# Three passes of high and low halves for the second convolution output slab and the output projection, with expert places released later

### What does this kernel compute?

```python
def conv_module(a, g, conv_w, conv_b, ln_g, ln_b, w_co, b_co):
    u = a * jax.nn.sigmoid(g)
    u = lax.conv_general_dilated(u, conv_w...) + conv_b
    u = jax.nn.silu(layer_norm(u, ln_g, ln_b))
    return u @ w_co + b_co
...
        merged = jax.nn.sigmoid(gate_a) * y_conv + jax.nn.sigmoid(gate_b) * y_gla
        mix = merged @ w_out[l] + b_out[l]
        x = layer_norm(DEEPNORM_ALPHA * x + mix, ln1_g[l], ln1_b[l])
        ffn = hier_moe(x, ...)          # router, top 2 of 64 experts, silu(x w1) * (x w3) @ w2
        x = layer_norm(DEEPNORM_ALPHA * x + ffn, ln2_g[l], ln2_b[l])
...
    second_block(x, mem, ...)           # four mixers over x, a gated merge and a feed-forward
```

### Which lines change?

The slabs `co1`, `wo0` and `wo1` are computed in three passes. Each is cut into four units. ScalarE copies a unit's high half into the buffers `parts` 12 to 15; VectorE writes the low half over the slab itself, in the ring. The two right-hand operands (the activated convolution and `merged`) get high and low halves as well. ScalarE makes the high halves of the first eight units (`co1`, `wo0`) right after the sigmoids of `gb`, the other four in a loop over the tiles of `merged`. The `parts` buffers lie on expert places 4 and 5, so these are now among the last in `PLACES`, and the `moe_read` counts come later: one after `co0`, two after `co1`, five after the last `wo` group (before: two after `ga1`, two after `co0`, one after `co1`, one after each `wo` slab's last group, one after them).

```diff
+class OutSplit:
+    UNITS = [(slab, i) for slab in ("co1", "wo0", "wo1") for i in range(4)]
+    BUFS = 8
+    FIRST = 4 * len(InSplit.SLABS)
+    def __init__(self, K):
+        self.K = K
+        whole = lambda s: K.parts(s).rearrange("p (k t) -> p k t", k=DT)
+        self.conv, self.merged = (whole(7), whole(6)), (whole(9), whole(8))
+    def columns(self, slab, i):
+        return (slice(0, DT), slice(i * P, i * P + P)) if slab == "co1" else (slice(2 * i, 2 * i + 2), slice(0, 512))
+    def part(self, n, low):
+        slab, i = self.UNITS[n]
+        k, c = self.columns(slab, i)
+        if low:
+            return self.K.ring_parts[self.K.ring1.slot(slab)][:, :].rearrange("p (k n) -> p k n", k=DT)[:, k, c]
+        return self.K.parts(12 + n % self.BUFS // 2, 1024, 1024 * (n % 2)).rearrange("p (k n) -> p k n", n=c.stop - c.start)
+    def high(self, L, n):
+        slab, i = self.UNITS[n]
+        k, c = self.columns(slab, i)
+        src = self.K.slab(self.K.ring1.wait_landed(L.eng, slab))[:, k, c]
+        if n >= self.BUFS:
+            self.K.banks1.wait_full(L.eng, f"co{4 + n - self.BUFS}")
+        L.done(L.eng.activation(self.part(n, 0), src, ACT.Copy), self.K.sem("in_high"))
+    def low(self, L, n):
+        slab, i = self.UNITS[n]
+        k, c = self.columns(slab, i)
+        L.eng.wait_ge(self.K.sem("in_high"), self.FIRST + n + 1)
+        L.done(L.eng.tensor_tensor(self.part(n, 1), self.K.slab(self.K.ring1.slot(slab))[:, k, c],
+                                   self.part(n, 0).bitcast(F32), ALU.subtract), self.K.sem("in_low"))
...
@@ block1_pe
     slab_tiles("ga1", "ga", 4)
-    for i in (0, 1):
-        pe.drain().then_inc(S(f"moe_read{i}"), FREED)
...
-    for s in range(2):
-        pe_slab_tiles(K, pe, B, R, f"co{s}", tiles("co", 4 * s, 4), cu)
-        pe.drain().then_inc(S(f"moe_read{2 + s}"), FREED)
-        if s == 0:
-            pe.drain().then_inc(S("moe_read4"), FREED)
-    m8 = K.tiles(8, DT)
+    pe_slab_tiles(K, pe, B, R, "co0", tiles("co", 0, 4), cu)
+    pe.drain().then_inc(S("moe_read0"), FREED)
+    out = OutSplit(K)
+    pe.wait_ge(S("x_low"), DT + 1)
+    for n in range(4):
+        b = B.take(pe, f"co{4 + n}")
+        out.wait_low(pe, n)
+        for j in range(DT):
+            ins = three_passes(pe, K.psum[:, b, 0:T], [out.part(n, i)[:, j, :] for i in range(2)],
+                               [p[:, j, :] for p in out.conv], j == 0, j == DT - 1)
+        ins.then_inc(B.full[b], 1)
+    R.last_group["co1"] = "co7"
+    for i in (1, 2):
+        pe.drain().then_inc(S(f"moe_read{i}"), FREED)
     for t in range(TT):
         for s in range(2):
-            w = K.slab(R.wait_landed(pe, f"wo{s}"))
             b = B.take(pe, f"wo{t}_{s}")
             for j in range(DT):
+                n = 4 + 4 * s + j // 2
+                if t == 0:
+                    out.wait_low(pe, n)
                 if s == t == 0:
-                    pe.wait_ge(S("merged1"), j + 1)
-                ins = pe.matmul(K.psum[:, b, :], m8[:, j, t * P:(t + 1) * P], w[:, j, :], start=(j == 0),
-                                stop=(j == DT - 1))
+                    pe.wait_ge(S("merged_low"), j + 1)
+                ins = three_passes(pe, K.psum[:, b, :], [p[:, j, t * P:(t + 1) * P] for p in out.merged],
+                                   [out.part(n, i)[:, j % 2, :] for i in range(2)], j == 0, j == DT - 1)
             ins.then_inc(B.full[b], 1)
             if t == TT - 1:
                 R.last_group[f"wo{s}"] = f"wo1_{s}"
-                pe.drain().then_inc(S(f"moe_read{5 + s}"), FREED)
-    pe.drain().then_inc(S("moe_read7"), FREED)
+    for i in range(3, RSLABS):
+        pe.drain().then_inc(S(f"moe_read{i}"), FREED)
@@ block1_act
         evac(f"gb{m}", K.tiles(9, DT)[:, m, :], ACT.Sigmoid, bias=K.v("b_gb", m))
+    out = OutSplit(K)
+    for n in range(8):
+        out.high(L, n)
     act.wait_ge(S("second_in"), 32)
     L.done(act.activation(K.A(6), K.A(10), ACT.Square), S("mem_squares"))
     act.preload_act_table(ACT.Sqrt)
...
+    B.wait_full(act, "go7")
+    L.done(act.activation(out.conv[0], K.tiles(4, DT), ACT.Copy), S("x_high"))
     act_std(K, L, B, "mem_ms", K.A(5, T, 1756), "rms_eps")
+    for m in range(DT):
+        if m >= 4:
+            out.high(L, 4 + m)
+        act.wait_ge(S("merged1"), m + 1)
+        L.done(act.activation(out.merged[0][:, m, :], K.tiles(8, DT)[:, m, :], ACT.Copy), S("merged_high"))
+    act.preload_act_table(ACT.Sqrt)
@@ block1_dve
     for m in (4, 5):
         gate_gla(m)
+    out = OutSplit(K)
+    for n in range(2):
+        out.low(L, n)
...
     for m in (6, 7):
         gate_gla(m)
+    for n in range(2, 4):
+        out.low(L, n)
+    B.wait_read(dve, "mem_ms")
+    dve.wait_ge(S("x_high"), DT + 1)
+    L.done(dve.tensor_tensor(out.conv[1], K.tiles(4, DT), out.conv[0].bitcast(F32), ALU.subtract), S("x_low"))
...
+    def merged_low(m):
+        dve.wait_ge(S("merged_high"), m + 1)
+        L.done(dve.tensor_tensor(out.merged[1][:, m, :], ga[:, m, :], out.merged[0][:, m, :].bitcast(F32), ALU.subtract),
+               S("merged_low"))
     for m in range(DT):
         gate_conv(m)
+        if m:
+            merged_low(m - 1)
+        if m < 4:
+            out.low(L, 4 + m)
+        elif m > 4:
+            out.low(L, 3 + m)
...
+    merged_low(DT - 1)
+    out.low(L, 11)
...
-PLACES = (4, 5, 2, 3, 6, 0, 1, 7)
+PLACES = (2, 3, 6, 4, 5, 0, 1, 7)
```

More of the change, by code:

```diff
@@ L222 @@
                r0=O_R, r1=O_R + 512, ga0=O_GA, ga1=O_GA + 512, gb0=O_GB, gb1=O_GB + 512)
+GLA_CONV = dict(gla_in=1, conv_sum=2, conv_centred=3)
+HGRN_END = dict(att_done=1, end_below=2, keys_end=3)
 class Chip:
@@ L236, in __init__ @@
         self.parts_of = sb("parts", SHARED_COLS, F32R)
-        self.ring = sb("ring", RING2 * SLOT_COLS)
+        with nc.sbuf_tensor("ring", [P, RING2 * SLOT_COLS], F32) as self.ring:
+            pass
+        self.ring_parts = [sb(f"ring_parts{i}", SLOT_COLS, F32R) for i in range(RING2)]
         self.arena = sb("arena", 4 * 2048)
@@ L517, in wait_low @@
         eng.wait_ge(self.K.sem("in_low"), n + 1)
+class OutSplit:
[27 more added lines that the diff above has]
+                                   self.part(n, 0).bitcast(F32), ALU.subtract), self.K.sem("in_low"))
+    def wait_low(self, eng, n):
+        eng.wait_ge(self.K.sem("in_low"), self.FIRST + n + 1)
 def block1_pe(K, pe):
@@ L646, in block1_pe @@
     slab_tiles("ga1", "ga", 4)
-    for i in (0, 1):
-        pe.drain().then_inc(S(f"moe_read{i}"), FREED)
     for s in range(2):
         pe_slab_tiles(K, pe, B, R, f"gb{s}", tiles("gb", 4 * s, 4), x)
-    pe.wait_ge(S("gla_in"), 1)
+    pe.wait_ge(S("gla_conv"), GLA_CONV["gla_in"])
     y = K.tiles(7, DT)
     pe_slab_tiles(K, pe, B, R, "go0", tiles("go", 0, 4), y)
-    pe.wait_ge(S("conv_sum"), 1)
+    pe.wait_ge(S("gla_conv"), GLA_CONV["conv_sum"])
     conv, squares = K.tiles(3, DT), K.tiles(1, DT)
@@ L798, in block1_act @@
     act.preload_act_table(ACT.Sqrt)
-    act.wait_ge(S("conv_centred"), 1)
+    act.wait_ge(S("gla_conv"), GLA_CONV["conv_centred"])
     L.done(act.activation(K.A(1), K.A(3), ACT.Square), S("conv_squares"))
@@ L941, in block1_dve @@
         norm_heads(pair)
-    dve.sem_inc(S("gla_in"), 1)
+    dve.sem_inc(S("gla_conv"), 1)
     some_taps(range(DT), CW * DT)
     dve.wait_ge(taps, CW * DT)
-    dve.sem_inc(S("conv_sum"), 1)
+    dve.sem_inc(S("gla_conv"), 1)
     ga, gb = K.tiles(8, DT), K.tiles(9, DT)
@@ L965, in block1_dve @@
     L.read(dve.tensor_tensor(conv, conv, wide(ps[:, b, 0:T], DT), ALU.subtract), B, "conv_mean")
-    dve.sem_inc(S("conv_centred"), 1)
+    dve.sem_inc(S("gla_conv"), 1)
     for m in (4, 5):
         gate_gla(m)
+    out = OutSplit(K)
+    for n in range(2):
+        out.low(L, n)
     dve_rstd(K, L, B, "conv_var", K.rstd(0))
@@ L1053, in block1_sp @@
     sp.dma_start(moe_views(K).w_router, d["w_router"].rearrange("(k p) n -> p k n", p=P)).then_inc(S("router_in"), 16)
-    sp.wait_ge(S("gla_in"), 1)
+    sp.wait_ge(S("gla_conv"), GLA_CONV["gla_in"])
     K.banks1.wait_full(sp, "ga7")
@@ L1689, in second_pe @@
     gates(3, 0)
-    pe.wait_ge(S("keys_end"), 1)
+    pe.wait_ge(S("hgrn_end"), HGRN_END["keys_end"])
     for t in range(TT):
@@ L1723, in second_pe @@
         scores("ms", h, V.mq, lambda h, r: V.mk[r, h // 2, :])
-    pe.wait_ge(S("att_done"), 1)
+    pe.wait_ge(S("hgrn_end"), HGRN_END["att_done"])
     pe.wait_ge(S("hstate"), NC - 1)
@@ L1900, in second_act @@
     gates(1, 1)
-    act.wait_ge(S("end_below"), 1)
+    act.wait_ge(S("hgrn_end"), HGRN_END["end_below"])
     L.done(act.activation(K.A(4, 1024), K.A(4, 1024), ACT.Exp), S("end_exp"))
-    act.wait_ge(S("keys_end"), 1)
+    act.wait_ge(S("hgrn_end"), HGRN_END["keys_end"])
     L.done(act.activation(K.A(4, 1024), K.A(3, 1024), ACT.Exp), S("start_exp"))
@@ L2151, in second_dve @@
             decay_level(n + 1)
-    dve.sem_inc(S("att_done"), 1)
+    dve.sem_inc(S("hgrn_end"), 1)
```

(4 more changed lines are left out.)

### What does the profiler show before the change?

How to read it: one execution, slowest core, us unless ns; L and a number is a source line. 1 busy time by engine, 2 the same in 40 slices (tenths; PEclk the granted TensorE clock), 3 DMA queues, 4 the chain that set the end, 5 groups by cost and what they waited for, 6 DMA issues and landing times.

```text
span 1782.3 us, 20861 instructions
## 1 busy us (share of the span) xinstructions
PE 1436.0 (81%) x8490; PEld 906.8 (51%) x8490; DVE 592.1 (33%) x1033; ACT 366.0 (21%) x534; POOL 0.7 (0%) x6
## 2 busy tenths in 40 slices
PE   8999999867656665667666656676999999989998
PEld 7789885422212221222122211221888878769997
DVE  5797944211101110011001110111353458444664
ACT  4445120200001010000000100000331341145443
POOL 0000000000000000000000000000000000000000
PEclk9999999988878888888788988888999999989999
DMA  8432555799999999999999999999532312455540
GB/s 356 158 142 96 206 217 229 317 428 428 429 427 428 429 428 429 428 428 429 429 428 429 428 428 429 429 428 405 182 136 95 142 48 102 173 186 189 189 166 24
DMA packets 69376, 530.16 MB, mean 297 GB/s; under 512 B 5682, under 2 KB 7986, under 8 KB 42308
## 3 DMA queue, kind: packets, MB, share of 16 engines
q1 hardware_dynamic: 69316, 529.34, 72.6%
HBM read 528.27 MB, written 1.05 MB: 297 GB/s over the span
## 4 chain that ended last, share of the span: by engine, by line
PE 50%; DMA 45%; DVE 3%; issue 1%; ACT 1%; DVEq 0%; SPq 0%; ACTq 0%
DMA shared<-in_w 30%; PE psum L352 17%; DMA ring<-in_w 14%; PE psum L434 6%; PE psum L435 6%; PE psum L436 6%; PE psum L1193 3%; PE psum L679 2%; PE psum L1217 2%; PE psum L1781 2%; PE psum L538 1%; DVE shared L1987 1%; PE psum L1226 1%; PE psum L1596 1%; PE psum L1612 1%
## 5 line engine op out<-in xcount | busy, mean ns | idle before, releaser
L434 PE MATMUL psum<-parts 128*128 128x256 f32 (+1 forms) x744 | 228.3, 307 | 1.0 <-DVEq L2226 1.0
L435 PE MATMUL psum<-parts 128*128 128x256 f32 (+1 forms) x744 | 227.0, 305 | 0.0
L436 PE MATMUL psum<-parts 128*128 128x256 f32 (+1 forms) x744 | 226.8, 305 | 0.0
L1193 PE MATMUL psum<-shared,arena 128*32 128x512 f32 x1024 | 148.0, 710 | 83.3 <-DMA shared<-in_w 83.3
L1193 PE MATMUL psum<-ring,arena 128*32 128x512 f32 x1024 | 143.7, 695 | 71.5 <-DMA ring<-in_w 71.5
L352 PE MATMUL psum<-arena,ring 128*128 128x256 f32 x896 | 198.2, 382 | 0.4 <-issue 0.4
L352 PEld LDWEIGHTS psum<-arena,ring 128*128 128x128 f32 x896 | 171.0, 192 | 24.8 <-issue 1.6
L1392 DVE TENSOR_TENSOR shared<-shared,psum 128x512 f32<-128x512 f32 x16 | 11.0, 688 | 459.7 <-PE psum L1193 459.7
L434 PEld LDWEIGHTS psum<-parts 128*128 128x128 f32 x744 | 144.1, 194 | 10.4 <-issue 4.9
L436 PEld LDWEIGHTS psum<-parts 128*128 128x128 f32 x744 | 144.0, 194 | 5.4
L435 PEld LDWEIGHTS psum<-parts 128*128 128x128 f32 x744 | 144.0, 194 | 5.4
(11 more groups left out here) (249 smaller groups left out, 1357.4 us busy)
## 6 DMA issues: line engine op xcount, KB each, us to landing
shared<-in_w SPq DMA_DIRECT2D x96, 2048.0 KB, 35.5
ring<-in_w SPq DMA_DIRECT2D x96, 2048.0 KB, 35.6
ring<-in_w_in SPq DMA_DIRECT2D x18, 2048.0 KB, 8.3
ring<-in_w_ffn_gate_up SPq DMA_DIRECT2D x11, 2048.0 KB, 8.6
ring<-in_w_gate SPq DMA_DIRECT2D x8, 2048.0 KB, 7.7
ring<-in_w_ffn_down SPq DMA_DIRECT2D x5, 2048.0 KB, 7.8
ring<-in_w_out SPq DMA_DIRECT2D x4, 2048.0 KB, 9.8
ring<-in_w_gla_out SPq DMA_DIRECT2D x2, 2048.0 KB, 7.8
```

Of the source, the lines that this page charges most:

```text
L434: pe.matmul(out, w[0], x[0], start=start, stop=False)
L435: pe.matmul(out, w[0], x[1], start=False, stop=False)
L436: return pe.matmul(out, w[1], x[0], start=False, stop=stop)
L1193: m = pe.matmul(ps[slots, bank, :], V.picked[:, k, slots], w[:, e, j, :], start=(k == 0), stop=(k == DT - 1))
```

### How fast was the old version?

| what | value |
|---|---|
| time, median of 3 runs | 1784.12 us (1776.5 to 1785.12) |
| the profiled execution's own time, and its span | 1784.1 us, 1782.3 us |
| TensorE (PE) busy, share of the span | 1436.0 us, 81% |
| VectorE (DVE), ScalarE (ACT) busy | 592.1 us, 366.0 us |
| chain that ended last, by engine | PE 50%, DMA 45%, DVE 3% |
| DMA rate from 420 to 1230 us | 428 GB/s |
| first load of an expert slab into a used place | issued at 331.95 us |
| `x_rows`, `gains`, `w_conv_out`, `w_out`: issue to landing, 186 to 250 us | 10.1, 8.6, 7.7, 7.8 us |
| one load of a ScalarE activation table | 1.28 us |
| granted TensorE clock, 180 to 345 us | 1.00 |
| granted TensorE clock, 420 to 1230 us | 0.85 |

### What did the forecast say?

The prediction took the DMA-saturated expert stream as the bound, so only its start could move: last wo group 2 us later (310 instead of 308) plus 3 us for late loads, 5 us slower, 1789 us, between 1780 and 1796.

### Faster or slower?

Run time went up by 0.6%.

The change made the kernel slower: 1793.75 us (median of 8 runs, 1791.73 to 1797.45) against 1785.2 us (median of 8 runs of the kernel before in the same measurement). The ratio to the kernel before is 1.006, 95% interval 1.0044 to 1.0077; that is 10.7 us of 1785, where the two medians differ by 8.6 us.

The account below looks back on a forecast made before the run.

Parts of the forecast that it names:

- The path: Expert weight stream after the first block: DMA-bound at 428 GB/s until about 1230 us, so the change only moves its start.
- ScalarE's wait: First block: four wo0 copies wait until 235.0 us ahead of both squares; convolution squares end near 244.5, needed at 237.35.
- VectorE's list: First block: gates start at 264 us, about 29 us of gates, lows and merged lows; last merged low at 293.
- The clock: TensorE products: fp32 0.44 or 0.87 us, three passes 0.36 or an estimated 0.67; last wo group at 310, no slowdown named.
- The late release: After the last wo group: five expert slabs instead of three plus gains, 11.5 MB, 27 us; stream starts 3 us later still.
- The strongest way to the other side: wo0 lands early, ScalarE hides the copies, TensorE's 9 us less 3 us reaches the stream: 1778 us; faster given 0.08.
- TensorE's saving: First block, three passes instead of fp32: co1 saves 2.5 us, both wo slabs 6.5 us, 9 us in whole.

### Why was the prediction right about the path and too low in the size?

**What happened.** The main cause is the order of ScalarE's list. Its four copies of high halves of `wo0` stand ahead of the memory squares and the convolution squares. `wo0` landed at 234.0 us; the copies took 4.4 us, the memory squares and the table load behind them 3.2 us, and the convolution squares ended at 243.5 instead of 235.0 us. So TensorE sat idle for 6.9 us before the variance group and ran it at about half clock (6.74 us instead of 3.62), and everything up to the last product of the first block came later. With only these four copies moved behind the squares the kernel took 1783.8 us, ratio to the kernel before 0.9995 (0.9982 to 1.0008): the whole loss was gone. The Trainium skill's page "PSUM — Partial Sum Buffer", section "Engine vs sequencer instructions", calls the queues of ScalarE and VectorE strictly first in, first out. This trace agrees: ScalarE did nothing for 9.43 us ahead of the copies, while the memory squares, which ran at 213.9 us in the kernel before, stood behind them until 238.4 us.

**The path: right.** The prediction said that the saturated stream of expert weights lets the change act only through the time at which the stream starts, and that this is set by the last `wo` group. The last slab was used 10.5 us later than before, and the ratio of 1.006 is 10.7 us. The size was too low: 1789 us were forecast, 1793.75 measured. The prediction gave a chance of 0.71 to a change within 0.5%; the measured one lies at that edge, 0.6% by the ratio and 0.48% by the two medians.

**ScalarE's wait: right, with its size.** The prediction let the copies wait for `wo0` until 235.0 us and put the memory squares and the table load behind them. The convolution squares were forecast to end near 244.5 us and ended at 243.5.

**VectorE's list: right in the total.** It was put at 29 us of gates, lows and merged lows from the first gate to the last merged low half; it took 29.1, from 266.28 to 295.34 us. The three kinds that the prediction names take 19.2 us of that. Another 8.3 us are the memory's reciprocal and scalings, the residual and two memsets, which it does not name. With these moved out of the list the kernel took 1788.0 us, ratio 1.0014 (1.0 to 1.0028).

**The clock: the term that was missing, and so the step that made the size too low.** The prediction took every matmul at its duration from the profile before, where the granted clock in this part is 1.00, and so put the last `wo` group at 310 us. It ended at 315.3. Both waits that the change makes were followed by a granted clock near one half: 0.54 from 243.5 to 250.3 us and 0.51 from 295.3 to 301.0. The first added 3.1 us to the variance, so the gates began at 266.3 instead of 264, although the squares were 1 us earlier than forecast; the second set 13 matmuls 0.43 us apart instead of 0.23, 13 x 0.20 = 2.6 us. With unused matmuls in the two waits, and nothing else moved, the variance took 3.72 us and the last `wo` group ended at 310.4 us, as forecast. The Trainium skill's page "TensorE: Matmul & The Clock Gate", section "What's actually happening", says that the throttled state is the default and that activity releases it. The trace agrees: 0.54 after 6.8 us without work, 1.00 where unused matmuls filled most of the wait. The price of such a wait is not fixed: with VectorE's list shortened, 7.0 us of idle time were followed by a variance of 5.10 us instead of 6.72.

**The late release: right in the stage, open in the time.** The prediction added 3 us for five slabs, instead of three, that wait for the last `wo` group. In the changed kernel that group ended 7.3 us later than before and the last slab was used 10.5 us later, 3.2 us more. With the late release alone, all products in fp32, the last slab was used 3.1 us later than before. The measured time did not rise (ratio 0.9988, 0.9977 to 1.0): in the profiled execution the time behind the experts was 5.9 us shorter than before, with a granted clock of 1.00 instead of 0.90 in one stretch of 50 us. Why it did is not known, so the 3 us are shown for the stage and not for the whole time.

**The strongest way to the other side: needed two edits.** The prediction gave 1778 us if ScalarE hid the copies. Hiding them gave 1783.8 us, since VectorE's list then still held the first `wo` group until 284.4 us. With the list shortened as well the kernel took 1778.1 us, ratio 0.9965 (0.9948 to 0.9983). TensorE's saving of about 9 us is real: the last `wo` group then ended 9.4 us earlier than before. The last slab was used 5.5 us earlier, so the later stream keeps about 4 us of it, near the 3 us forecast.

### What carries over to other kernels?

When work is added to an engine that is not the bottleneck, look at where in its list the work stands, and at the operand that arrives last: a copy whose data lands late holds back every item behind it, also those that could have run in the idle time before, however idle the engine is on average. Check each list that feeds the critical engine, since removing one delay may only uncover the next. Where a change opens a wait of several microseconds on TensorE, price the matmuls behind the wait at the lower clock (here 1.5 and 3.1 us more for one group after 7 us without work).

### What did the runs show of the hardware that was not expected?

In the second block, where the change only merges semaphores and the other edits do nothing, the same stretch of 50 us had a granted clock of 0.90 in five of the seven profiled executions (the kernel before and the changed kernel among them) and 1.00 in two (the late release alone, and the unused matmuls). The time from the last addition of the experts' outputs to the end was 536.9 to 537.3 us in the five, 531.2 and 533.0 us in the two. The last expert's products, untouched as well, took 7.2 us at a granted clock of 1.00, 8.5 at 0.84 and 11.4 at 0.58 in three executions. What decides the clock there stays open. So a difference of some 5 us (0.3%) between two single executions of this kernel says nothing by itself, and a median moves with the share of short executions in it; the stage's own rows say where a change acts.
